# Hybrid decoder block with 32 experts: the last weight pieces in 1 MB transfers, and the last expert's down projection by column halves

**Profile.** How to read it: one execution, slowest core, us unless ns; L and a number is a source line. 1 busy time by engine, 2 the same in 40 slices (tenths; PEclk the granted TensorE clock), 3 DMA queues, 4 the chain that set the end, 5 groups by cost and what they waited for, 6 DMA issues and landing times.

```text
span 1221.5 us, 15287 instructions
## 1 busy us (share of the span) xinstructions
PE 1163.0 (95%) x6802; PEld 591.9 (48%) x6802; DVE 302.1 (25%) x466; ACT 249.0 (20%) x355; POOL 236.7 (19%) x201
## 2 busy tenths in 40 slices
PE   9999999999999999999999998999999999899996
PEld 9998878998333333333333333333333333333332
DVE  5448363224411221121122112111211211121112
ACT  6396686445101000000000000000000000000001
POOL 5979769882001000000000000000000000000000
PEclk9999999999999999999999999999999999999999
DMA  9644537848999999999999999999999999999994
GB/s 320 208 138 138 172 104 270 323 149 370 382 425 428 423 429 427 432 432 430 430 432 431 431 434 430 429 430 429 431 433 436 429 430 430 429 429 412 427 428 200
DMA packets 44702, 451.56 MB, mean 370 GB/s; under 512 B 4916, under 2 KB 5272, under 8 KB 27736
## 3 DMA queue, kind: packets, MB, share of 16 engines
q1 hardware_dynamic: 44632, 450.54, 89.0%
HBM read 449.48 MB, written 1.05 MB: 369 GB/s over the span
## 4 chain that ended last, share of the span: by engine, by line
PE 61%; DMA 32%; DVE 3%; issue 2%; ACT 1%; POOL 1%; DVEq 0%; ACTq 0%; POOLq 0%
DMA ring<-in_w_down 20%; PE ps L1274 19%; PE ps L1298 12%; PE ps L864 9%; DMA spare_quad<-in_w_down 7%; DMA kv_quad<-in_w_down 6%; PE ps L807 6%; PE ps L1245 3%; PE ps L1320 2%; PE ps L1177 2%; PE ps L828 1%; PE ps L1311 1%; PE ps L1196 1%; PE ps L895 1%; DVE small L1929 1%
## 5 line engine op out<-in xcount | busy, mean ns | idle before, releaser
L514 POOL TENSOR_TENSOR w_parts<-ring,w_parts 128x512 fp32r<-128x512 f32 x162 | 220.2, 1397 | 44.0 <-ACT w_parts L1492 30.4
L1274 PE MATMUL ps<-ring,xs 128*64 128x512 f32 x688 | 151.8, 595 | 6.4 <-DMA ring<-in_w_gu 6.4
L2228 DVE TENSOR_SCALAR xbuf<-ps 128x512 f32<-128x512 f32 x32 | 22.1, 692 | 524.8 <-PE ps L1274 524.8
L1298 PE MATMUL ps<-ring,xbuf 128*64 128x512 f32 x576 | 128.1, 595 | 16.1 <-DMA ring<-in_w_down 16.1
L1274 PE MATMUL ps<-ring,nT 128*64 128x512 f32 x560 | 123.5, 594 | 2.7 <-DMA ring<-in_w_gu 2.7
L1754 ACT ACTIVATE xbuf<-xbuf 128x512 f32<-128x512 f32 x32 | 20.2, 631 | 466.2 <-DVE xbuf L2228 466.2
L864 PE MATMUL ps<-w_parts,xT_hi 128*128 128x512 f32 x352 | 110.4, 395 | 0.0
L1274 PEld LDWEIGHTS ps<-ring,xs 128*64 128x64 f32 x688 | 47.9, 137 | 102.1 <-issue 90.3
L1492 ACT ACTIVATE w_parts<-ring 128x2048 fp32r<-128x2048 f32 x41 | 78.2, 1915 | 65.1 <-PE ps L864 39.4
L1764 ACT ACTIVATE xbuf<-ps 128x512 f32<-128x512 f32 x31 | 18.5, 597 | 338.0 <-PE ps L1320 338.0
L1298 PEld LDWEIGHTS ps<-ring,xbuf 128*64 128x64 f32 x576 | 43.9, 137 | 89.2 <-issue 85.1
(11 more groups left out here) (319 smaller groups left out, 1273.9 us busy)
## 6 DMA issues: line engine op xcount, KB each, us to landing
ring<-in_w_gu SPq DMA_DIRECT2D x24, 4096.0 KB, 41.4
ring<-in_w_gu SPq DMA_DIRECT2D x30, 2048.0 KB, 15.0
ring<-in_w_down SPq DMA_DIRECT2D x12, 4096.0 KB, 39.6
spare_quad<-in_w_gu SPq DMA_DIRECT2D x8, 4096.0 KB, 41.0
kv_quad<-in_w_gu SPq DMA_DIRECT2D x8, 4096.0 KB, 41.4
ring<-in_w_in SPq DMA_DIRECT2D x24, 1024.0 KB, 5.2
ring<-in_w_down SPq DMA_DIRECT2D x12, 2048.0 KB, 14.9
kv_quad<-in_w_gu SPq DMA_DIRECT2D x10, 2048.0 KB, 15.8
```

The costliest lines, as they stand in the source:

```text
L514: ops.tensor_tensor(w_lo[:, m % SPLIT, c], ring_slot(m)[:, c], w_hi[:, m % SPLIT, c], ALU.subtract).then_inc(lo_ready[name], 1)
L1274: i = mm(ps[64 * half:64 * half + 64, 4 + q, :], xg[:, k, (j % GE) * SLOTS:(j % GE + 1) * SLOTS], w[:, q * FF + half * 512:q * FF + half * ...
L1298: i = mm(ps[64 * half:64 * half + 64, 6, :], turned[:, k, :], w[:, k % 4, half * 512:(half + 1) * 512], start=(k == 0), stop=(k == FF // P ...
L2228: V.tensor_scalar(gl, ps[:, 4, :], LIM, None, ALU.min).then_inc(gl_ready, 1)
```

**Starting point.**

| | us |
|---|---|
| median of 3 runs (lowest, highest) | 1224.56 (1222.91, 1224.81) |
| the profiled execution | 1223.25 |
| its span, first to last instruction | 1221.5 |
| TensorE busy | 1163.0 (95%) |
| VectorE, ScalarE, GpSimd busy | 302.1, 249.0, 236.7 |
| DMA, mean over the span | 370 GB/s |

**Task.**

```python
def expert_block(args):
    xb, e = args
    gu = xb @ w_gu[e] + b_gu[e]
    g_lin = jnp.minimum(gu[..., :D_FF], SWIGLU_LIMIT)
    u_lin = jnp.clip(gu[..., D_FF:], -SWIGLU_LIMIT, SWIGLU_LIMIT)
    act = g_lin * jax.nn.sigmoid(SWIGLU_ALPHA * g_lin) * (u_lin + 1.0)
    return act @ w_down[e] + b_down[e]

yb = lax.map(expert_block, (xin, blk_expert)).reshape(n_rows, d)
y = jnp.zeros((t, d), hn.dtype).at[row_tok].add(yb * row_gate[:, None].astype(yb.dtype), mode='drop')
...
h = h + moe_ffn(...)
return rms_norm(h, g_final)
```

**Change tried.**

1. Five pieces (`TORN`) are fetched in two transfers of 1 MB each, each with a semaphore: the last gate-up piece of expert 31, and the four down pieces of experts 30 and 31. TensorE waits for the second megabyte only ahead of the row tile that needs it.
2. Expert 31's down weights come from a further input, `w_last`, laid out by column halves: piece 0 holds all eight row tiles of columns 0 to 511, piece 1 those of columns 512 to 1023. `down_last(half)` does the eight matmuls of one half, into partitions 64 `half` to 64 `half` + 63 of bank 5 instead of 6.
3. Each half is copied and combined by itself: `combine_last(0)` ahead of the overflow branch, `combine_last(1)` behind it with the signals. Combine 30 moves into down 31, between its `k` = 3 and 4.
4. To have semaphores for this, the overflow loop uses 4 homes instead of 8, GpSimd multiplies the router weights by their gain some instructions later and signals on `consts`, and VectorE's `cbm` goes by its step counter.

```diff
-OLD_PAIRS = 8
+OLD_PAIRS = 4
+LAST_BANK = 5
+TORN = (gu_at(NE - 1, GU_PR - 1), dn_at(NE - 2, 0), dn_at(NE - 2, 1), dn_at(NE - 1, 0), dn_at(NE - 1, 1))
...
+        yb_end = nT_flat[:, 768:1280]
+        def last_half(w):
+            return w.rearrange("p a (k n) -> p (a k) n", n=SW)
...
+                if torn is None:
+                    sp_.dma_start(w, src).then_inc(full, 16)
+                else:
+                    sp_.dma_start(w[:, 0:1, :], src[:, 0:1, :]).then_inc(full, 16)
+                    sp_.dma_start(w[:, 1:2, :], src[:, 1:2, :]).then_inc(torn, 16)
...
+            def fetch_last(w, half, full, torn):
+                dst = last_half(w)
+                sp_.dma_start(dst[:, 0:4, :], w_last[half, :, 0:4, :]).then_inc(full, 16)
+                sp_.dma_start(dst[:, 4:8, :], w_last[half, :, 4:8, :]).then_inc(torn, 16)
...
-            pool.wait_ge(late_in, 48)
-            nc.gpsimd.tensor_tensor(wr[:], wr[:], gmoe[:].unsqueeze(2).broadcast_to([P, KD, NE]),
-                                    ALU.mult).then_inc(wr_ready, 1)
-            pool.wait_ge(wr_ready, 1)
             for i in range(4):
...
+            pool.wait_ge(late_in, 48)
+            nc.gpsimd.tensor_tensor(wr[:], wr[:], gmoe[:].unsqueeze(2).broadcast_to([P, KD, NE]),
+                                    ALU.mult).then_inc(consts, 1)
...
-            pe.wait_ge(wr_ready, 1)
+            pe.wait_ge(consts, N_CONST + 3)
...
+            def combine_last(half, done=None):
+                r = slice(64 * half, 64 * half + 64)
+                for b in range(TB):
+                    i = mm(ps[:, 2 * b + half, :], hotT_last[r, b, :], yb_end[r, :], start=False, stop=False,
+                           skip_group_check=True)
+                    if done is not None:
+                        i.then_inc(done, 1)
...
+                    if torn is not None and k == KD - 1:
+                        pe.wait_ge(torn, 16)
...
-                    if tail and k == FF // P - 2:
-                        pe.wait_ge(tail_full, 16)
+                    if torn is not None and k % 4 == 2:
+                        pe.wait_ge(torn[k // 4], 16)
...
+            def down_last(half, between=None):
+                full, count, w = main_home(dn_at(NE - 1, half))
+                pe.wait_ge(full, count)
+                for k in range(FF // P):
+                    if k == 4:
+                        if between is not None:
+                            between()
+                        pe.wait_ge(torn_in[dn_at(NE - 1, half)], 16)
+                    i = mm(ps[64 * half:64 * half + 64, LAST_BANK, :], actT_last[:, k, :], last_half(w)[:, k, :],
+                           start=(k == 0), stop=(k == FF // P - 1), skip_group_check=True)
+                i.then_inc(chunk_used, 1)
...
+                if n == NE - 1:
+                    break
                 pe.wait_ge(yb_ready, n + 1)
                 combine()
-                if n == NE - 1:
-                    break
...
-            down(lambda c: main_home(dn_at(NE - 1, c)), tail=True, turned=actT_last)
+            def combine_ahead():
+                pe.wait_ge(yb_ready, NE)
+                combine()
+            down_last(0, combine_ahead)
+            down_last(1)
+            pe.wait_ge(yb_half, 1)
+            combine_last(0)
...
             with pe.If(overflow_cond(pe)):
...
             pe.wait_ge(yb_last, 1)
-            combine(y_done, each=True, hot=hotT_last)
+            combine_last(1, y_done)
...
+            dve.wait_ge(chunk_used, FRONT_CH + NE * EXP_PR - 1)
+            V.tensor_copy(yb_end[0:64, :], ps[0:64, LAST_BANK, :]).then_inc(yb_half, 1)
             with dve.If(overflow_cond(dve)):
...
-            take_down(FRONT_CH + NE * EXP_PR, NE - 1).then_inc(yb_last, 1)
+            dve.wait_ge(chunk_used, FRONT_CH + NE * EXP_PR)
+            V.tensor_copy(yb_end[64:128, :], ps[64:128, LAST_BANK, :]).then_inc(yb_last, 1)
...
+    last = np.ascontiguousarray(inputs["w_down"][0, NE - 1].reshape(P, FF // P, 2, SW).transpose(2, 0, 1, 3))
+    args.append(nc.dram_tensor("in_w_last", last.shape, mybir.dt.from_np(last.dtype), kind="ExternalInput").ap())
```

More of the change, by code:

```diff
@@ L256, in build @@
           w_sb_out, w_out, g_xattn, g_mem, w_xq, w_xkv, w_xo, g_moe, w_router, b_router,
-          w_gu, b_gu, w_down, b_down, g_final, out):
+          w_gu, b_gu, w_down, b_down, g_final, w_last, out):
     mats = {"w_in": w_in[0], "w_xkv": w_xkv[0], "w_ssd_out": w_ssd_out[0], "w_sb_out": w_sb_out[0],
@@ L499, in build @@
                   "sel_ready"))
[L500 removed]
+        hot_kept, last_moved, yb_half = sem("hot_kept"), sem("last_moved"), sem("yb_half")
+        torn_in = {m: sem(f"torn_in{m}") for m in TORN}
         dve_step, act_step = sem("dve_step"), sem("act_step")
         out_sem, out_ready = sem("out_sem"), sem("out_ready")
[L503 removed]
+        seeded, deviation, once_in = sem("seeded"), sem("deviation"), sem("once_in")
         rounded, hn_lo_ready = sem("rounded"), sem("hn_lo_ready")
@@ L1236, in turn_gates, with combine @@
                 t.then_inc(rk_done, 1)
-            def combine(done=comb_done, each=False, hot=hotT):
+            def combine():
                 for b in range(TB):
-                    if b and each:
-                        i.then_inc(done, 1)
                     for half in range(2):
                         r = slice(64 * half, 64 * half + 64)
-                        i = mm(ps[:, 2 * b + half, :], hot[r, b, :], yb[r, :], start=False, stop=False,
+                        i = mm(ps[:, 2 * b + half, :], hotT[r, b, :], yb[r, :], start=False, stop=False,
                                skip_group_check=True)
-                i.then_inc(done, 1)
+                i.then_inc(comb_done, 1)
+            def combine_last(half, done=None):
[5 more added lines that the diff above has]
+                        i.then_inc(done, 1)
             def down_bias(b):
@@ L1260, in final_gain, with gate_up @@
                 i.then_inc(fin_done, 1)
-            def gate_up(j, homes, with_gathers=False, between=None):
+            def gate_up(j, homes, with_gathers=False, between=None, torn=None):
                 xg = xgT[j // GE]
@@ L1284, in gate_up, with down @@
                         between()
-            def down(homes, tail=False, between=None, turned=actT):
+            def down(homes, between=None, torn=None):
                 for k in range(FF // P):
@@ L1336, in _ @@
                 gate_up(n % BODY, lambda c, n=n: main_home(gu_at(n, c)), with_gathers=n == 0,
-                        between=turn_first if n == 1 else None)
+                        between=turn_first if n == 1 else None,
+                        torn=torn_in[gu_at(n, GU_PR - 1)] if n == NE - 1 else None)
                 if n == 0:
@@ L1364, in _ @@
                 down(lambda c, n=n: main_home(dn_at(n - 1, c)),
-                     between=turn_last if n == NE - 1 else second_gather if len(ks) > 1 else None)
+                     between=turn_last if n == NE - 1 else second_gather if len(ks) > 1 else None,
+                     torn=[torn_in[dn_at(n - 1, c)] for c in range(DN_PR)] if n == NE - 1 else None)
                 if len(ks) > 2:
@@ L1937, in _ @@
             dve.wait_ge(cb_done, 1)
-            V.tensor_tensor(cbm[:], ps[:, 5, :].rearrange("p (c l) -> p c l", c=4),
-                            u_incl.unsqueeze(1).broadcast_to([P, 4, P]), ALU.mult).then_inc(cbm_ready, 1)
-            dve.wait_ge(cbm_ready, 1)
+            step(V.tensor_tensor(cbm[:], ps[:, 5, :].rearrange("p (c l) -> p c l", c=4),
+                                 u_incl.unsqueeze(1).broadcast_to([P, 4, P]), ALU.mult))
             dve.wait_ge(xs_out, 4)
```

37 lines of the change are left out of this document (25 added, 12 removed).

**Predicted.** The weight stream bounds the bulk, TensorE's own order the last slice. Pieces' gain, lost pairing and the branch sum to 3.04 us lost at the last combine: 1224.56 + 3.04 = 1227.6 us, range 1225.2 to 1230.6.

**Outcome.** Run time stayed within half a per cent, up by 0.34%.

The changed kernel takes 1228.72 us (median of 7 runs) against 1225.45 us for the kernel before, run beside it: by the medians 3.3 us slower. The ratio, formed over all the runs of each and not of the two medians, is 1.0034 with a 95% interval of 1.0025 to 1.0044, which stands for 4.2 us (3.1 to 5.4). The profiled execution took 1227.93 us with a span of 1226.1 us, 4.6 us more than the span of the earlier trace rows.

The account below looks back on a forecast made before the run.

Parts of the forecast that it names:

- The 1 MB pieces: Gate-up 31 and down 30: smaller transfers let TensorE start sooner; down 30's last instruction 1.78 us earlier, landing unchanged.
- A lone column group: Down 31, half 0: instructions on one column group alone start 0.43 us apart, not 0.22; k=4 at 1206.37.
- Half 1's start: Down 31: half 1 overtakes 16 queued entries and starts beside half 0's k=4 at 1206.38.
- Strict order: Rival, down 31: half 1 waits for half 0's last instruction; 5.0 to 6.1 us lost; chance 0.20 (or part of it).
- The branch: TensorE's overflow branch between the two last combines: waits for half 0's copy (1210.81), starts at 1211.7, delays the last combine.
- ends with the queue: Bound taken for the overflow branch: it ends 0.45 us after half 0's combine, at 1215.82; loss 3.04 us.
- the fixed bound: Other bound for the overflow branch: always 3.47 us long, ending at 1215.2; loss 2.42 us.
- order, as forecast: Down 31's last instruction, half 1: starts at 1212.87 against 1211.44 before, a loss of 1.43 us.

Follow-up runs that it names:

- the alternating order: Changed kernel with expert 31's products issued alternately (half 0 k=4, half 1 k=0, and so on); median 3.1 us above the kernel before, ratio 1.0024.
- the alternating one with a wait fewer: Same alternation of halves on the changed kernel, with half 0's combine and its copy wait moved behind TensorE's branch; 1.4 us above the kernel before, 1.0013.
- the fall-through: Kernel before plus 1 MB transfers, TensorE's branch turned so the last combine is entered without a jump; ratio 0.9995 to the kernel before.

**Why the prediction came out so, point by point.**

**The 1 MB pieces: right, but for the landing.** Forecast 1.78 us at down 30's last instruction. Counted from the landing of the last whole gate-up piece, it starts 16.3 us after it with the pieces alone and 18.0 before: 1.7 earlier. Counted from the last landing, down 31's last product gains 1.96 (+3.36 to +1.40), for that landing itself comes later. What the prediction left out: the stretch from the last whole gate-up piece to the last megabyte took 24.80 us instead of 24.46, 0.3 longer (24.72 to 25.75 in the other kernels with small pieces): a term that the prediction put at nothing.

**A lone column group: right.** 0.43 us per instruction, combine 30 inside at 0.52 + 1.92, k = 4 at 1207.79 against 1206.37 forecast, later by the 1.4 us of the landing alone.

**Half 1's start: the step that failed.** I took the overtaking that the earlier trace rows show over six entries and let it reach over sixteen. It reaches over six and no further, in two kernels with different distances. Half 1 so started 3.18 us after the forecast: 1.4 by the landing, 1.77 by this. In the alternating order the 1.77 came back at the last product (+4.71 instead of +6.48). The Trainium skill (TensorE: Matmul & The Clock Gate, The mechanism) has matmuls start strictly in program order; the weight loads at 1209.56 show otherwise, for two column groups with no more than six entries between them. Strict order would have put half 1's first product at 1211.3.

**The branch: right in its place, wrong in its bound.** That half 0's copy gates it, and 0.9 us lie between, was so to 0.02 us. Of the two bounds I took "ends with the queue", as the nearer event; the changed kernel and the alternating one with a wait fewer show branches that ended without it. With the fixed bound the forecast would have been 0.6 us lower. In the changed kernel neither applied: half 1 came so late that the branch was over.

**The sum.** Forecast for the last combine's start: 3.04 us later. Measured in the trace: 4.60 = 1.43 (order, as forecast) + 1.77 (overtaking) + 1.45 (the later start of down 31, with its landing) - 0.05 (small steps). Of the landing, 1.14 belongs to that execution; what is left, 3.46, agrees with the 3.3 us of the medians and lies in the interval of the ratio. So it is luck that 3.04 is close: a term too small (half 1, by 1.77), a term left out (the landing, 0.3) and a term too large (the branch, 1.6 us that weren't paid) nearly cancel. Of the 1.1 us between 1227.6 and 1228.72, 0.9 lies in the kernel before, whose median was 1224.56 in three runs and 1225.45 in seven.

**Part by part.** The pieces alone stand at -0.5 us, the whole change at +3.3: splitting expert 31 by column halves costs some 3.8 us (an estimate from the medians of two comparisons with the kernel before; by the ratios 4.3). Some 2 of them are half 1's place in the program and the wait ahead of the branch, which the alternating kernel with a wait fewer gets back. The rest, some 1.9, goes with the pairing of the two column groups, which the split gives up for most of the product: it is worth more than the earlier start.

**What to carry to other kernels.**

Two products that should share the array by column groups should stand next to each other in the program; six queued entries apart is the most that these traces show to overlap, and sixteen didn't. And before the end of a kernel is shortened, look for a taken jump of TensorE there: here its 3.3 us and more began soon after the last wait ahead of it, so a gain in front of it ended in it, unless the jump is moved to where the engine has slack.

**What the runs showed of the hardware that I had not expected.**

- A taken branch on TensorE lasts 3.3 to 3.8 us at the quiet end of the kernel (4.8 with two fetches in it) and 5.9 to 6.1 us while weights stream; one that is not taken, 0.08 to 0.09 us.
- In the seven traces of a jump at the end with one 16 KB fetch in it, a second one follows the first by 3.0 to 3.8 us (1209.97 and 1213.13 in the kernel before; 1215.22 and 1218.97 with the fall-through). Where it fell into the output's write, the stores took 3.7 and 3.9 us instead of 2.6.
- After 3.9 us of idleness at the end TensorE's clock came back at 0.50, and the last combine took 1.8 us more.
